# Depthwise convolution taps moved from TensorE to GpSimd and VectorE, and two modulation chunks moved into the gated unit

## What was changed

Neither diagonal matrices nor the jobs `cv0` and `cv1` exist any more. For the first two channel tiles, GpSimd does taps 0 to 7 and VectorE the other 23, and VectorE adds the two parts; for the last two tiles VectorE does all 31 taps, in two parts of 19 and 12 with the rotary part, chunks 5 and 6 and the score products between. Chunk 6 has a place of its own in the two halves of the buffers `y_cat` and `squares`, so chunk 7 is loaded earlier; the jobs `ada5` and `ada6` stand later. Chunks 20 and 21 are loaded when the S5 outputs are done, summed between the gated unit's parts, and their jobs stand before `gb3` and after `ms3`. The lag products stand later in the list, `kl7` behind `ms2`, and the addition of the skip term `s5_d` goes behind the `uu` copies.

```diff
-    jobs = [..., "ada4", "q0", "q1", "cv0", "k0", "k1",
-            "rot0", "rot1", "rot2", "rot3", "cv1", "va0", ..., "g0", "ada5",
-            "ro0", "ro1", "ada6", "rr0", "rr1", "mu", "g1", "kl0", "var",
-            "wo0.0", "wo0.1", "ada7", "kl1", "wo0.2", "ada8", "wo0.3", "ada9", "ms1"]
+    jobs = [..., "ada4", "q0", "q1", "k0", "k1",
+            "rot0", "rot1", "rot2", "rot3", "va0", ..., "g0",
+            "ro0", "ro1", "ada5", "rr0", "rr1", "ada6", "mu", "g1", "kl0", "var",
+            "wo0.0", "wo0.1", "ada7", "wo0.2", "ada8", "wo0.3", "kl1", "ada9", "ms1"]
...
-KL_AFTER = {1: 2, 6: 3, 12: 4}
-SIDE_ADA = {0: 15, 1: 16, 2: 17, 3: 18, 4: 19, 5: 20}
-SIDE_KL = {0: 5, 3: 6}
+KL_AFTER = {4: 2, 10: 3, 15: 4}
+SIDE_ADA = {0: 15, 1: 16, 2: 17, 3: 18, 4: 19}
+SIDE_KL = {2: 5, 5: 6}
...
-    jobs += ["f2.0.0", "f2.0.1", "kl7", "f2.0.2", "f2.0.3", "ada21", "ms2", "mms"]
+    jobs += ["f2.0.0", "f2.0.1", "f2.0.2", "f2.0.3", "ms2", "kl7", "mms"]
...
-    jobs += ["ga0", "ga1", "gb0", "gb1", "ga2", "ga3", "gb2", "gb3", "mk0", "ms3", "mk1"]
+    jobs += ["ga0", "ga1", "gb0", "gb1", "ga2", "ga3", "gb2", "ada20", "gb3", "mk0", "ms3", "ada21", "mk1"]
...
             if k < EARLY_ADA + 2:
                 job_wait(eng, f"ada{k - EARLY_ADA}")
             else:
-                eng.wait_ge(s("ada_acc"), k - 1 if k < 23 else k)
+                eng.wait_ge(s("ada_acc"), k - 2 if k < 9 else k - 1 if k < 20 else {20: 20, 21: 20, 22: 21, 23: 23}[k])
+                if k in (20, 21):
+                    eng.wait_ge(s("s5y"), 16)
             eng.dma_start(ada_slot(k), ada_source(k)).then_inc(ada_in(k)[0], 16)
...
+            weights = col("conv_w", 0, 2 * TAPS).rearrange("p (i t) -> p i t", i=2)
+            for tap in range(POOL_TAPS):
+                if tap:
+                    pool.wait_ge(s("taps"), 2 * tap - 1)
+                product = pool_product if tap else pool_taps
+                tt(product, a_pad[:, 0:2, tap:tap + T], weights[:, :, tap:tap + 1].broadcast_to([P, 2, T]), ALU.mult).then_inc(s("taps"), 1)
+                if tap:
+                    pool.wait_ge(s("taps"), 2 * tap)
+                    tt(pool_taps, pool_taps, pool_product, ALU.add).then_inc(s("taps"), 1)
...
             gated(0)
-            convolve(0, 0, DVE_TAPS)
+            convolve(0, 0, 13)
             gated(1)
             ada_mod(4)
-            convolve(1, 0, DVE_TAPS // 2)
-            add_taps(0)
-            convolve(1, DVE_TAPS // 2, DVE_TAPS)
+            convolve(0, 13, DVE_TAPS[0])
+            dve.wait_ge(s("conv"), 2 * DVE_TAPS[0])
+            dve.wait_ge(s("taps"), 2 * POOL_TAPS - 1)
+            tt(conv[:, 0:2, :], conv[:, 0:2, :], pool_taps, ALU.add).then_inc(s("cvadd"), 1)
+            convolve(1, 0, 19, kept=True)
...
-            add_taps(1)
             ada_acc(5)
+            ada_acc(6)
             for hd in range(4):
                 job_wait(dve, f"sc{hd}")
                 tt(sd[:, hd], ps2(f"sc{hd}"), dtab[:, hd], ALU.mult).then_inc(s("sd"), 1)
-            ada_acc(6)
+            convolve(1, 19, TAPS, resumed=True)
             ada_mod(5)
-            ada_acc(7, 0, 3)
+            ada_acc(7)
...
             for p in range(4):
                 for u in glu_units[p]:
                     split_low(GLU + u)
+                if p == 1:
+                    ada_acc(20)
+                elif p == 3:
+                    ada_acc(21)
+                    ada_mod(20)
                 dve.wait_ge(s("glus"), p + 1)
...
             split_low(SECOND)
             dve.wait_ge(s("memn"), 8)
+            ada_mod(21)
             norm(3)
```

More of the change, by code:

```diff
@@ L30 @@
 TAPS = 31
-PE_TAPS = 8
-DVE_TAPS = TAPS - PE_TAPS
+POOL_TAPS = 8
+DVE_TAPS = (TAPS - POOL_TAPS, TAPS)
 HEADS = 4
@@ L205, in ps @@
             if name in LATE_LAGS:
-                return bank[TURN["ms2"] % BANKS]
+                return bank[TURN["mms"] % BANKS]
             return bank[BANKS if name in ("ada0", "ada2") else BANKS + 1]
@@ L218, in build @@
         v_nat = big[:, 5248:6272].rearrange("p (k t) -> p k t", k=2)
-        diag = yt[:, :].rearrange("p (i m) -> p i m", i=2 * PE_TAPS)
+        pool_taps, pool_product = (v.rearrange("p (k t) -> p k t", k=2) for v in (prep[:, 768:1280], rs[:, :]))
         g_silu = big[:, 6272:7296].rearrange("p (k t) -> p k t", k=4)
@@ L562, in ada_in, with ada_slab @@
         def ada_in(k):
-            return s(f"ada_in{k % 4}"), 16 * (k // 4 + 1)
+            return s(f"ada_in{k % 4}"), 16 * (k // 4 + 1) + (16 if k >= 6 and k % 4 == 2 else 0)
         def ada_slot(k):
-            place = big[:, 4096:8192] if k == 2 else ring[2][:, :] if k == 3 else adas[k % 2 if k < 22 else 1][:, :]
+            place = big[:, 4096:8192] if k in (2, 21) else ring[2][:, :] if k == 3 else adas[k % 2 if k < 6 else (k + 1) % 2 if k < 20 else 1][:, :]
             return place.rearrange("p (k c) -> p k c", k=KT)
+        def ada_slab(k, slab):
+            if k == 6:
+                return (yt if slab < 4 else sq)[:, 512 * (slab % 4):512 * (slab % 4) + 512]
+            return ada_slot(k)[:, slab, :]
         def ada_source(k):
@@ L599, in load_win @@
                 if k == 0:
-                    sp.wait_ge(s("ada_acc"), 22)
+                    sp.wait_ge(s("ada_acc"), 20)
                     sp.wait_ge(s("win_out"), 16 * 8)
@@ L750, in _ @@
             assert done[0] == SCALAR_STEPS, done[0]
+            pool.wait_ge(s("rows_out"), 16)
+            pool.wait_ge(s("angle"), 16)
+            pool.wait_ge(s("amul"), 1)
+            settled()
+            weights = col("conv_w", 0, 2 * TAPS).rearrange("p (i t) -> p i t", i=2)
[7 more added lines that the diff above has]
+                    tt(pool_taps, pool_taps, pool_product, ALU.add).then_inc(s("taps"), 1)
             def load_rows():
                 pool.dma_start(tabw[:, 0:1024], bass.AP(pw_d.tensor, 1024 * k_next[0], [[8192, 8], [0, 16], [1, 1024]])).then_inc(s("rows_in"), 16)
-            pool.wait_ge(s("rows_out"), 16)
             pool.wait_ge(s("tab_out_set"), 16 * 2)
@@ L783, in _ @@
                 pool.wait_ge(s(f"bc_in{k % 2}"), 16 * (k // 2 + 1))
+                if k == 0:
+                    pool.wait_ge(s("cvadd"), 1)
                 n_ = slice(8 * k, 8 * k + 8)
@@ L978, in _ @@
                 if j:
-                    ada_load(act, 6)
+                    act.wait_ge(s("pool_step"), SCALAR_STEPS)
+                    act.dma_start(yt[:, :].rearrange("p (k c) -> p k c", k=4), ada_source(6)[:, 0:4]).then_inc(ada_in(6)[0], 16)
+                    ada_load(act, 7)
                 job_wait(act, f"ag{j}")
@@ L986, in _ @@
                         table_cosines(i)
[L987 to L998, removed]
             for j, name in enumerate(("q0", "q1", "k0", "k1")):
@@ L1004, in _ @@
                         table_cosines(i)
-                elif j == 1:
-                    diagonals(1)
-            ada_load(act, 7)
+            act.wait_ge(s("tab_out_late"), 16 * 2)
+            act.dma_start(sq[:, :].rearrange("p (k c) -> p k c", k=4), ada_source(6)[:, 4:8]).then_inc(ada_in(6)[0], 16)
             for j in range(2):
@@ L1021, in _ @@
             gate_silu(0)
-            act.wait_ge(s("tab_out_late"), 16 * 2)
+            act.wait_ge(s("ada_acc"), 7)
             for j in range(2):
@@ L1043, in _ @@
             squares(1, False)
+            s5_lags_out(1)
             split_high(2)
@@ L1073, in _ @@
                 split_high(FC + 2 * (b - FC2))
-                if b < 6:
+                if b < 4:
                     ada_load(act, 16 + b)
                 split_high(FC + 2 * (b - FC2) + 1)
-                if b in (3, 5):
-                    s5_lags_out({3: 5, 5: 6}[b])
-            s5_lags_out(7)
+                if b in (5, 7):
+                    s5_lags_out({5: 5, 7: 6}[b])
             squares(2, False)
@@ L1085, in _ @@
             root("ms2")
+            s5_lags_out(7)
             def negate(k):
@@ L1098, in decay_row @@
                                    scale=mag4[:, 4 * n + q:4 * n + q + 1]).then_inc(s("decay"), 1)
-            job_wait(act, "ada21")
+            job_wait(act, "ada19")
             for k in range(2):
@@ L1133, in _ @@
             split_high(GLU + 2)
-            ada_load(act, 22)
+            ada_load(act, 20)
+            ada_load(act, 21)
             act.dma_start(wsm[:, :, 0:64], a["w_fox_f"].rearrange("(k p) c -> p k c", p=P)).then_inc(s("late"), 16)
@@ L1145, in _ @@
                 act.activation(tmp3[:, 2 * p:2 * p + 2, :], ps2(f"gb{p}"), ACT.Sigmoid).then_inc(s("glus"), 1)
+            ada_load(act, 22)
             squares(3, False)
@@ L1512, in gated, with convolve @@
                 tt(a_pad[:, 2 * j:2 * j + 2, 15:15 + T], ps2(f"av{j}"), a_sig[:, 2 * j:2 * j + 2, :], ALU.mult).then_inc(s("amul"), 1)
-            def convolve(j, first, end):
+            def convolve(j, first, end, resumed=False, kept=False):
+                before = TAPS - DVE_TAPS[j]
                 for tap in range(first, end):
```

(60 more changed lines are left out.)

13 lines of the change are left out of this document (3 added, 10 removed), and 2 rows, old and new, of the table jobs.

## The computation

```
c_act = silu(c)
for layer in (0, 1):
    mod = c_act @ ada_w[layer] + ada_b[layer]          # 6 x 1024
    shift_m, scale_m, gate_m, shift_f, scale_f, gate_f = split(mod, 6)
    h = rmsnorm(x, norm_g[layer, 0]) * (1 + scale_m) + shift_m
    if layer == 0:
        a_val, a_gate, q, k, v, g = split(h @ w_in, ...)
        a = a_val * sigmoid(a_gate)                      # 512 channels
        a = depthwise_conv(a, conv_w)                    # 31 taps
        a = silu(layernorm(a + conv_b, cln_g, cln_b))
        r = silu(g) * head_rmsnorm(retention(rotary(q), rotary(k), v))
        mix = concat(a, r) @ w_out
    else:
        z = gelu(s5(h))
        mix = (z @ w_glu_a) * sigmoid(z @ w_glu_b)
    x = x + gate_m * mix
    h = rmsnorm(x, norm_g[layer, 1]) * (1 + scale_f) + shift_f
    x = x + gate_f * (square(relu(h @ w_fc1[layer])) @ w_fc2[layer])
# then rmsnorm and the second block (three attention branches, gated feed-forward)
```

## Where the time went without the edit

| | |
|---|---|
| median of 3 runs | 1213.38 us (1210.53 to 1223.66) |
| profiled execution | 1216.5 us, span 1214.6 us |
| TensorE busy | 1171.8 us (96%) |
| VectorE busy | 829.9 us (68%) |
| ScalarE busy | 543.2 us (45%) |
| GpSimd busy | 335.7 us (28%) |
| DMA | 265.75 MB, mean 219 GB/s |
| one GpSimd tensor-tensor operation of 128x512 | 1342 ns |

### Its profile

How to read it: one execution, slowest core, us unless ns; L and a number is a source line. 1 busy time by engine, 2 the same in 40 slices (tenths; PEclk the granted TensorE clock), 3 DMA queues, 4 the chain that set the end, 5 groups by cost and what they waited for, 6 DMA issues and landing times.

```text
span 1214.6 us, 23372 instructions
## 1 busy us (share of the span) xinstructions
PE 1171.8 (96%) x10176; PEld 1103.5 (91%) x10176; DVE 829.9 (68%) x954; ACT 543.2 (45%) x678; POOL 335.7 (28%) x524
## 2 busy tenths in 40 slices
PE   6999998999998988999999999999999999999998
PEld 6887787999998877999999998898899999999998
DVE  6997678766589588747986433758985566666633
ACT  3361233553233453436554333466488535543431
POOL 7108379987789036300000001000000031000000
PEclk9899998999998999999999999999999999999999
DMA  9997698999996655463745446444243354545541
GB/s 345 392 333 267 229 305 284 313 358 359 355 375 232 256 171 189 156 216 140 276 141 207 180 167 208 139 144 175 99 139 140 139 205 143 207 158 191 197 154 66
DMA packets 114757, 265.75 MB, mean 219 GB/s; under 512 B 7248, under 2 KB 10976, under 8 KB 114528
## 3 DMA queue, kind: packets, MB, share of 16 engines
q1 hardware_dynamic: 83056, 196.21, 45.5%
q10 hardware_dynamic: 25328, 47.07, 11.2%
q0 software_dynamic: 6272, 20.98, 5.3%
HBM read 249.30 MB, written 14.94 MB: 218 GB/s over the span
## 4 chain that ended last, share of the span: by engine, by line
PE 81%; DMA 9%; DVE 6%; issue 2%; SPq 2%; ACT 1%; POOL 0%; DVEq 0%; ACTq 0%
PE bank L2026 80%; DMA ada_slot<-in_ada_w 7%; DVE bank L1416 2%; DMA ring<-in_w_in 1%; DVE ring_split L1468 1%; SPq L595 1%; DVE rstd L1426 1%; SPq L596 1%; DVE ada_acc L1416 0%; DVE bank L1413 0%; PE bank L2589 0%; SPq L635 0%; ACT L892 0%; DVE h_in L1444 0%; DVE big L1589 0%
## 5 line engine op out<-in xcount | busy, mean ns | idle before, releaser
L2026 PE MATMUL bank<-squares_split,ring_split 128*128 128x256 f32 x1056 | 300.6, 285 | 0.0
L2026 PEld LDWEIGHTS bank<-squares_split,ring_split 128*128 128x128 f32 x1056 | 204.6, 194 | 0.0
L2026 PE MATMUL bank<-ada_slot_split,ring_split 128*128 128x256 f32 x432 | 122.3, 283 | 0.0
L1468 DVE TENSOR_TENSOR ring_split<-ring,ada_slot_split 128x2048 fp32r<-128x2048 f32 (+1 forms) x31 | 70.1, 2264 | 55.1 <-ACT ada_slot_split L964 55.1
L2026 PE MATMUL bank<-big_split,ring_split 128*128 128x256 f32 x352 | 99.5, 283 | 0.0
L1416 DVE SCALAR_TENSOR_TENSOR bank<-ada_slot,cact,bank 128x512 f32<-128x512 f32 x120 | 90.6, 755 | 3.9
L2026 PE MATMUL bank<-big_split,ada_slot_split 128*128 128x256 f32 x296 | 84.9, 287 | 0.0
L2026 PEld LDWEIGHTS bank<-ada_slot_split,ring_split 128*128 128x128 f32 x432 | 82.9, 192 | 0.0
L1468 DVE TENSOR_TENSOR ring_split<-ring,tabw_split 128x2048 fp32r<-128x2048 f32 x22 | 50.4, 2290 | 41.3 <-ACT tabw_split L964 41.3
L964 ACT ACTIVATE ada_slot_split<-ring 128x2048 fp32r<-128x2048 f32 (+1 forms) x31 | 58.2, 1883 | 45.0 <-PE bank L2026 28.9
L846 POOL TENSOR_TENSOR y_cat<-y_cat,tmp 128x512 f32<-128x512 f32 x8 | 10.7, 1342 | 235.8 <-DVE tmp L1932 235.8
(11 more groups left out here) (489 smaller groups left out, 3808.6 us busy)
## 6 DMA issues: line engine op xcount, KB each, us to landing
ring<-in_w_fc SPq DMA_DIRECT2D x32, 2048.0 KB, 9.0
ada_slot<-in_ada_w ACTq DMA_DIRECT2D x20, 2048.0 KB, 16.4
ring<-in_w_in SPq DMA_DIRECT2D x18, 2048.0 KB, 8.3
ring<-in_w_ffn_gate SPq DMA_DIRECT2D x5, 2048.0 KB, 7.8
ring<-in_w_ffn_up SPq DMA_DIRECT2D x5, 2048.0 KB, 7.9
ring<-in_w_ffn_down SPq DMA_DIRECT2D x5, 2048.0 KB, 8.0
ring<-in_w_out SPq DMA_DIRECT2D x4, 2048.0 KB, 8.3
ring<-in_w_branch SPq DMA_DIRECT2D x3, 2048.0 KB, 7.9
```

The source lines that it names most:

```text
L1468: tt(low, whole, high.bitcast(F32), ALU.subtract).then_inc(s("w_low"), 1)
L2026: return pe.matmul(*args, skip_group_check=True, **kw)
```

## On the chip

The edit cost 0.72% of the run time.

The kernel became slower. After the change it takes 1223.39 us in the median of 19 runs (1217.54 to 1231.87), the kernel before 1213.91 us in the same session (19 runs, 1206.22 to 1223.66). The ratio is 1.0072, with a 95% interval from 1.0053 to 1.0091. The profiled execution after took 1225.24 us, with a span of 1223.4 us against 1214.6 us.

What follows compares the result with a forecast made beforehand. TensorE was taken to set the pace around the convolution, the surviving gain bounded by the ninth chunk's landing. Terms -4 - 9 + 6 + 3 = -4 us gave 1209 us, range 1197 to 1220 in 8 of 10 cases.

Steps and rivals of the forecast that it cites:

- 4 us saved at the convolution: Convolution: 14 us of diagonal taps leave TensorE, most becomes waiting for VectorE; 4 us saved, bounded by the ninth chunk.
- 9 us saved in the feed-forward block: First feed-forward block, second half: chunks 20 and 21 leave VectorE, so TensorE no longer runs dry; about 9 us saved.
- 6 us lost at the opening of the S5 stage: S5 opening: last lag product behind the mean of squares, tables asked for about 10 us later, some 3 hidden; 6 lost.
- 3 us lost in the gated unit: Gated unit: 4 MB of chunk loads instead of 2 meet its weights, with 12 us of VectorE sums; 3 us lost.
- the load of the ninth chunk: Convolution's bound: this chunk lands at 180.72 before; its load should start 3 to 4 us earlier.
- The way to slower that the forecast named: Convolution saves nothing because VectorE limits it; late tables and weights cost 14 us against the 9: 1219 us.

## Looking back

### Why the prediction was wrong

The forecast was 1209 us, a sum of four terms: 4 us saved at the convolution, 9 us saved in the feed-forward block, 6 us lost at the opening of the S5 stage and 3 us lost in the gated unit. The kernel took 1223.39 us against 1213.91 us, a ratio of 1.0072 (1.0053 to 1.0091). Two terms held and two did not. The table gives the length of each stage in us, from the traces; the stages end with the first split of the norm ahead of the feed-forward block, with that block's last residual, with the opening of the S5 stage, with its last output, and with the first split of the norm behind the gated unit. Four of the rows are the changed kernel with one thing altered: the gated unit's five small loads issued ahead of chunks 20 and 21; the load of chunk 7 issued behind the table stores; chunks 20 and 21 put back into the feed-forward block (the convolution's half alone); the lag products put back. The chunks' half alone is the kernel before with only chunks 20 and 21 moved.

| kernel | to the norm | feed-forward block | to the S5 stage | S5 | gated unit |
|---|---|---|---|---|---|
| before | 198.15 | 216.36 | 7.48 | 79.51 | 58.43 |
| after | 200.28 | 205.85 | 14.32 | 77.75 | 71.45 |
| small loads first | 196.33 | 205.04 | 13.69 | 79.13 | 65.37 |
| chunk 7 behind the stores | 190.29 | 203.60 | 13.76 | 78.25 | 73.74 |
| both of these | 190.00 | 204.69 | 13.60 | 79.16 | 64.95 |
| chunks' half alone | 198.54 | 216.12 | 6.62 | 73.99 | 73.28 |
| convolution's half alone | 200.67 | 215.38 | 14.53 | 77.38 | 58.44 |
| lag products back | 199.60 | 213.88 | 6.62 | 82.09 | 73.12 |

**The main cause is the gated unit, a term taken at 3 us that measures 13.0.** The stage takes 58.43 us before, 58.44 us with the chunks left in the feed-forward block, and 71 to 74 us wherever chunks 20 and 21 are issued at its head with the small loads behind them. The forecast looked at bandwidth and at VectorE's sums, and not at the engine that issues. ScalarE issues the two chunk loads and then five small ones on the same queue, and it also has to split the weights. With 4 MB ahead of them, two small loads held ScalarE for 12.40 and 6.14 us, the split of the fourth of eight pieces of the stage's weights began at 520.24, 19.58 us after ScalarE's last computation, and TensorE stood for 9.1 us. Issued ahead of the chunks, the same two loads took 0.61 and 0.88 us, TensorE waited 2.8 us, and the stage took 65.37 us: 6.1 us of the 13.0 are this order of issue. In the medians that edit gave 0.38% (4.6 us), and 0.47% (5.7 us) when it was made on top of the repair at the convolution told below. The other 6.9 us stay as long as the chunks are loaded there, and the trace with the small loads ahead shows where they lie. TensorE waits 2.8 us for a split of weights that come late: they landed 16.9 us after their issue, 12.7 us before the change. Behind that wait its granted clock is 0.83 on average from 520 to 530 us, about 1.7 us by estimate (0.17 of those 10 us). The chunk's job ahead of `gb3` adds 0.9 us (ScalarE's last two sigmoids stand 6.65 us apart instead of 5.76), and the sums of chunk 21 ahead of the last residual add 1.5 us (13.72 us from the last sigmoid to the norm instead of 12.18). So of the 10 us by which the term was off, 6.1 are the order of issue, which the forecast left out, and 3.9 are late weights, sums and clock, which it took too small.

On this the Trainium skill says, on its page "DMA: Bandwidth & Descriptors", in the section "Issuing engines are not separate DMA queues", that loads of several engines end on the same 16 DMA engines, and that issuing from several saves only the sequencer's time for it, "which is usually small relative to the DMA itself". The first part agrees with the trace (a DMA share of 1.03 and 1.07 from 500 to 520 us, with weights and chunks mixed). The second, which the page states as the usual case, doesn't hold here: 18.5 us of a computing engine went into two issues, against 1.5 us in the other order.

**The convolution, taken at 4 us saved, saved nothing.** In the profiled execution it lost 2.1 us; the four kernels with this convolution and chunk 7 loaded early reach the norm at 196.33 to 200.67, the two with the old one at 198.15 and 198.54, so neither a loss nor a gain is clear of the spread. The step that failed: the forecast expected the load of the ninth chunk to start 3 to 4 us earlier, and to bound the gain. It started 1.5 us earlier and landed at 182.70 instead of 180.72. TensorE did lose the 14 us of work, and did come to wait for VectorE, as forecast, but VectorE itself was kept idle from 98.06 to 107.31. Its rotary part waits for the angle tables to be stored, and the change put the load of half of chunk 6 and of chunk 7 on the queue ahead of these stores: the last one landed 25.8 us after its issue. With the load of chunk 7 behind the stores it landed after 10.8 us, the rotary part began at 97.95, the norm came at 190.29 and the kernel took 1217.56 us (ratio 1.0018, 0.9994 to 1.0043). So the load that was moved along with the taps cost 10 us at that mark, 6.5 us in the medians. Without it the mark comes 7.9 us earlier than before (198.15 against 190.29), twice the forecast. That is the taps' move together with an emptier queue: in this kernel 1 MB stands ahead of the stores, in the kernel before it was the 2 MB of chunk 6, and its last store landed at about 102.5. No run separates the two.

**The feed-forward block, taken at 9 us saved, gave 10.5, in part by luck.** The reading that VectorE's slab sums starved TensorE there was right, but not complete. The chunks taken out alone gave nothing (216.12 us, TensorE waiting 8.2 us for GpSimd's set), and the lag products moved later, with the chunks left in the block, gave 1.0 us (215.38 us). The changed kernel with the lag products at their old places gave 2.5 us (213.88 us). Only both together gave 203.60 to 205.85 us, in four kernels. The later lag products are therefore a condition of this gain; the forecast had counted them as a cost only.

**The late tables, taken at 6 us lost, cost 6.8.** In all five kernels with `kl7` behind `ms2` the S5 stage opens 13.6 to 14.5 us behind the block, in the three with `kl7` ahead of it 6.6 to 7.5 us behind. This term was right, and it can't be had back by a mere return of the lag products: the S5 stage opened 7.7 us sooner behind the block, but the block lost 8.0 of its 10.5 us again, and the kernel took 1230.29 us, with the S5 stage and the gated unit longer by 4.3 and 1.7 us, which stays unexplained.

The sum by the traces is +2.1 - 10.5 + 6.8 - 1.8 + 13.0 - 0.9 = +8.7 us, beside 8.8 us between the spans. These are single executions, and the parts of 1 to 2 us are not clear of their spread: the S5 stage, which no run set out to change, took from 73.99 to 82.09 us. Of the 13 us by which the forecast's -4 missed it, 10 lie in the gated unit and 6 at the convolution; the block, the S5 stage and the rest took 3 or so back. The way to slower that the forecast named, 1219 us by a convolution that saves nothing and late tables and weights, had the right places. It was too mild on the gated unit. With both orders of issue put right the kernel took 1210.32 us (ratio 0.9971, 0.9946 to 0.9995), within 1.3 us of the forecast's 1209. That is no proof of the forecast's sum: in that kernel's trace the convolution gives 8.2 us instead of 4, the block 11.7 instead of 9, and the gated unit costs 6.5 instead of 3.

### What to carry to other kernels

When a load is moved, read what stands behind it on the same queue and what else the issuing engine has to do: here a load of 2 MB put ahead of a store delayed whoever waited for the store (25.8 us to landing against 10.8), and small loads behind large ones held the issuing engine itself (12.40 us against 0.61). Issue the small and the urgent ones first, and give bulk that nobody waits for soon the last place. And a stage that is starved for two reasons can gain next to nothing when one of them is taken away (0.2 to 2.5 us here, 10.5 with both); try the parts of a change alone before a gain is put down to one of them.

### What the runs showed of the hardware

The issue of a DMA had no fixed price. The same small load (`in_w_in`, 16 columns of a row) took 3.81 us of ScalarE before, behind one chunk of 2 MB, 12.40 us behind two chunks, and 0.61 us ahead of them. The long issue did not always fall on the same load: with the chunks moved into the gated unit and nothing else changed, the first three small loads took 3.33, 3.77 and 13.12 us, in that order. What in the queue holds the issue no trace here shows.
